# A DeltaNet mixer whose block inverse is held as 64x64 diagonal blocks until its last level

## The chip, the cores and the metric

The kernel runs on the 8 cores of one Trainium2 chip. Every core runs the same program on its own data and writes 64 of the 512 output rows. The metric is the device time in microseconds of the slowest core.

## The reference

Two layers over a sequence of 512 tokens of width 1024: a gated DeltaNet mixer, then sliding-window attention, each followed by an MLP and a gated embedding. The change is inside the DeltaNet mixer. For each of its 8 heads the sequence is cut into chunks of 64 tokens, and a unit lower-triangular 64x64 matrix of each chunk is solved against a right-hand side:

```python
lower = jnp.where(strict, jnp.einsum("bhncd,bhnkd->bhnck", k_beta, k) * decay, 0.0)
a_mat = lower + jnp.eye(CHUNK, dtype=jnp.float32)
sol = lax.linalg.triangular_solve(a_mat, rhs, left_side=True, lower=True, unit_diagonal=True)
...
v_new = u_n - jnp.einsum("bhcd,bhde->bhce", w_n, state)
o = jnp.einsum("bhcd,bhde->bhce", q_n, state) + jnp.einsum("bhck,bhke->bhce", a_n, v_new)
state = state * jnp.exp(gl_n)[..., None, None] + jnp.einsum("bhcd,bhce->bhde", k_n, v_new)
```

The kernel uses tiles of 128 tokens in place of chunks of 64. That is the same recurrence with a 128x128 unit lower-triangular matrix per tile.

## The kernel before

Every core computes the whole mixer for the 512 tokens that end at its own 64, and only the last 128 rows afterwards. The mixer is a software pipeline over the 8 heads, written out by hand per engine. `steps()` gives ten steps. In step i the head `p` = i+1 is projected, the head `a` = i gets its Gram matrices and the inverses of its 16x16 diagonal blocks, the inverse of the head `c` = i-1 grows from 16x16 blocks to the whole 128x128 triangle, and the head `b` = i-2 walks its recurrence over four tiles. `dn_step_pe`, `dn_step_act`, `dn_step_dve` and `dn_step_pool` hold the order of one step on TensorE, ScalarE, VectorE and GpSimd. On TensorE the calls `fill(n)` put projection matmuls (lines 199 to 205) between the dependent pieces.

The inverse. VectorE inverts the 32 diagonal blocks of 16x16 of all four tiles at once (`pairs_inverse`, `blocks_inverse`, `blocks_out`, lines 1087 to 1114), after a round trip through DRAM has brought them to one block a partition (`lower_sp`). SyncE writes the results and their transposes into `invD`, an image of 128x128 tiles in DRAM with zeros elsewhere, and reads it back as whole tiles into `inv` and `invT` (`blocks_sp`, lines 614 and 617). Then come NL = 3 levels, for blocks of 16, 32 and 64. At each level and for each of the four tiles:

- `lower(i)` (line 870): TensorE multiplies the strict lower part `lowT` with `inv`, four fp32 matmuls 128x128x128. The profile shows two records for each of them, so x8.
- `masked(i)` (line 1067): VectorE multiplies the 128x512 result by `maskLev` into `tMask`.
- `corner(i)` (lines 884 and 887): TensorE multiplies by the inverse again, four matmuls. The last level uses line 887, with the operands swapped, which gives the transpose.
- `grown(i)` (line 1074): VectorE adds the result to `inv`, and at the last level writes the sum to `solT`.
- `inv_tr(i)` (line 897), after levels 0 and 1: four TensorE transposes of `inv`, one record each, which ScalarE copies to `invT` (`inverse`, line 978).

The recurrence of head `b` goes `solve(n)` (line 813), `solved(n)` (DVE, line 1020), `update(n)` (lines 822, 825), `advance(n)` (lines 1028, 1030, 1035), `walk(n)` (lines 798, 800), `residual(n)` (line 1013). Its last part goes through `tail` and gives the normed output, which `out_tr` (line 911) transposes. `queries_tr` (line 736) waits for line 1035.

Outside the mixer, line 1458 sums pairs of rows in the second MLP by a 128x128 by 128x64 fp32 matmul, between the weight matmuls of line 199, whose results go in turn to the upper and the lower 64 partitions of PSUM. Lines 1634 and 1642 belong to the attention: transposes of 64 rows, and scores over 64 rows with 128 stationary and 128 moving columns. Line 499 makes cumulative sums of the gates, with 32 moving columns.

GpSimd prepares the constants at the start (`consts_pool`): after the zero images it raises `blank_ok`, on which SyncE fills `invD` with zeros, then it makes `maskLev`. Its next work is `prep_pool`, a part of the split of the weights (line 190).

Of the kernel before, what the change touches and what calls it, by code (L numbers as in the profile page):

```python
# [15 lines left out]
F32 = mybir.dt.float32  # L16
# [83 lines left out]
def hybrid_trunk(nc, x, x_own, p_own, pos_own, prev_bias, panels, gate_w, cols_a, conv_cols, dn_a_log, dn_dt_bias,  # L100
                 kv_bias, q_bias, out_bias, sink_cols, norm_final, out):
    ctx = ExitStack()
    with ctx:
# [127 lines left out]
        maskLev = sbd("maskLev", [P, len(LEVELS), P])  # L231
# [65 lines left out]
        BROW = B16 * (P + 1)  # L297
        lowBlk = sbd("lowBlk", [P, B16 * (B16 + 1)])
# [4 lines left out]
        invD = nc.dram_tensor("inv_blocks", [2, NB, BROW], F32, kind="Internal")  # L303
# [9 lines left out]
        def consts_pool(pool):  # L313
# [15 lines left out]
            for m in (maskIncl, maskLow, maskLev):  # L329
                g.memset(m[:], 1.0)  # L330
# [10 lines left out]
            g.memset(blk[:, 1, 0:B16 * B16:B16 + 1], 1.0)  # L341
            pool.drain()
            pool.sem_inc(blank_ok, 1)
            for i, b in enumerate(LEVELS):
                n = P // (2 * b)
                v = maskLev[:, i, :].rearrange("p (a b) -> p a b", b=2 * b)
                keep(v, -b, [[-2 * b, n], [0, 2 * b]], 1)
                keep(v, 2 * b - 1, [[2 * b, n], [0, 2 * b]], -1)
                keep(v, b - 1, [[0, n], [-1, 2 * b]], 0)

# [158 lines left out]
        gA, decT, decC = (t4(work[:, i, :]) for i in (4, 5, 7))  # L509
        lowF = [work[:, 6, :], work[:, 9, :]]  # L510
# [85 lines left out]
        def diagonal(d):  # L596
            return d[:, :, 0:B16 * P].rearrange("w b (r c) -> b w r c", c=P)[:, :, :, 0:B16]
# [9 lines left out]
        def blocks_sp(sp, a):  # L607

            sp.wait_ge(blk_ok, a + 1)
            for w in range(2):  # L610
                if a:

                    sp.wait_ge(blk_in[w], 16 * a)
                sp.dma_start(diagonal(invD.ap())[:, w], blk[0:NB, w, 0:B16 * B16].rearrange("b (r c) -> b r c", c=B16)).then_inc(blk_out[w], 16)
            for w, dst in enumerate((inv[a % 2], invT[a % 2])):
                sp.wait_ge(blk_out[w], 16 * a + 16)
                sp.dma_start(dst, whole(invD.ap())[:, w]).then_inc(blk_in[w], 16)

        def dn_sp(sp):
            sp.wait_ge(blank_ok, 1)  # L620
            for w in range(2):
                sp.dma_start(invD.ap()[w].rearrange("b r -> (b r)").rearrange("(p c) -> p c", p=P), terms[:]).then_inc(blank_out, 16)
# [148 lines left out]

        VTR = 1
# [4 lines left out]
        def dn_step_pe(pe, b, c, a, p, out0=None, out_limits=(0, 0)):  # L777
# [82 lines left out]
            def lower(i):  # L860
                if c is None:
                    return
                if i == 0:
                    pe.wait_ge(blk_in[0], 16 * c + 16)
# [3 lines left out]
                else:  # L868
                    pe.wait_ge(x_ok, NL * c + i)
                per_tile(lambda t: nc.tensor.matmul(bank[BY][:, rng(t)], lowT[c % 2][:, t, :], inv[c % 2][:, t, :],  # L870
                                                    start=True, stop=True)).then_inc(t_done, 1)

            def corner(i):
# [5 lines left out]
                else:  # L879
                    if a is not None:  # L880
                        pe.wait_ge(att_ok, a + 1)
                    pe.wait_ge(blk_in[1], 16 * c + 16)
                if i < NL - 1:
                    per_tile(lambda t: nc.tensor.matmul(bank[BX][:, rng(t)], invT[c % 2][:, t, :], tMask[:, t, :],  # L884
                                                        start=True, stop=True)).then_inc(p_done, 1)
                else:
                    per_tile(lambda t: nc.tensor.matmul(bank[BX][:, rng(t)], tMask[:, t, :], invT[c % 2][:, t, :],
                                                        start=True, stop=True)).then_inc(p_done, 1)

            def inv_tr(i):  # L890
# [6 lines left out]
                per_tile(lambda t: nc.tensor.transpose(bank[BZ][:, rng(t)], inv[c % 2][:, t, :], ident[:])).then_inc(xtr_done, 1)  # L897
# [60 lines left out]
        def dn_step_act(act, b, c, a, p, pieces):  # L958
# [15 lines left out]
            def inverse(i):  # L974
# [3 lines left out]
                c_.copy(invT[c % 2], t4(bank[BZ])).then_inc(xtr_ok, 1)  # L978
# [25 lines left out]
        def dn_step_dve(dve, b, c, a, p, pieces):  # L1004
# [58 lines left out]
            def masked(i):  # L1063
# [3 lines left out]
                tt(tMask, t4(bank[BY]), bm(maskLev[:, i, :]), ALU.mult).then_inc(t_ok, 1)  # L1067
# [897 lines left out]
```

## Time and profile before

| | us |
|---|---|
| median of 3 runs | 604.49 |
| lowest and highest run | 602.96, 615.53 |
| the profiled execution, its own time | 602.72 |
| its span on the slowest core (core 4) | 601.0 |
| spans of the eight cores | 592.5 to 601.0 |

The page of the slowest core, its first two parts. The digits are busy tenths in 40 equal slices of the span, of 15 us each:

```profile
PE 510.2 (85%) x2452; PEld 329.5 (55%) x2452; DVE 256.0 (43%) x639; ACT 162.9 (27%) x409; POOL 155.8 (26%) x214
PE   0398869898989898986967999999998958999972
PEld 0367768787878787865643444444444333444420
DVE  0355666877878787677343000000012352110123
PEclk9999979999999999999796999999999968999998
DMA  7930424242324242426897999999998847999981
```

PE is the matmul side of TensorE and PEld its weight loads, which overlap it. DVE is VectorE, ACT ScalarE, POOL GpSimd, SP SyncE. The mixer is the stretch from about 30 to 322 us (slices 2 to 21). After it come the first MLP, the attention at about 460 to 505 us and the second MLP.

### The profile page before, as it was taken

The page shows a single profiled execution, that of the slowest core. Times are in us where ns is not written, and L with a number is a line of the kernel's source. Part 1 is how long each engine was busy: PE and PEld are TensorE (multiplying, and loading weights), DVE is VectorE, ACT ScalarE, POOL GpSimd, SP SyncE. Part 2 cuts the span into 40 slices and gives each one's busy share as a digit, 9 for nine tenths or more (in the row PEclk, how much of TensorE's full clock was granted, in tenths as well). Part 3 has the DMA queues.
Part 4 walks back from the last instruction along what each step waited for, and adds up shares of the span by engine and source line. Part 5 has one row for each costly group of instructions (what it writes and reads, how often), then busy time and mean ns, then how long its engine had stood idle before and what let it go on. Part 6 is the DMA issues. An engine that isn't in the chain of part 4 may idle for free.

```text
span 601.0 us, 7086 instructions; the slowest of 8 cores (592.5 to 601.0 us)
## 1 busy us (share of the span) xinstructions
PE 510.2 (85%) x2452; PEld 329.5 (55%) x2452; DVE 256.0 (43%) x639; ACT 162.9 (27%) x409; POOL 155.8 (26%) x214
## 2 busy tenths in 40 slices
PE   0398869898989898986967999999998958999972
PEld 0367768787878787865643444444444333444420
DVE  0355666877878787677343000000012352110123
ACT  3576524444444443331002000000022032100022
POOL 2527754655555556450001000000001100000000
PEclk9999979999999999999796999999999968999998
DMA  7930424242324242426897999999998847999981
GB/s 194 313 134 1 160 57 142 61 140 62 139 59 143 58 142 58 143 63 212 268 339 274 268 320 334 301 285 310 290 279 280 271 149 192 344 306 339 330 302 25
DMA packets 58195, 121.48 MB, mean 202 GB/s; under 512 B 17648, under 2 KB 30064, under 8 KB 58160
## 3 DMA queue, kind: packets, MB, share of 16 engines
q1 hardware_dynamic: 58160, 121.03, 64.0%
q8 instruction: 20, 0.33, 0.2%
q14 instruction: 15, 0.12, 0.1%
HBM read 117.60 MB, written 3.41 MB: 201 GB/s over the span
## 4 chain that ended last, share of the span: by engine, by line
issue 50%; PE 23%; DVE 15%; DVEq 4%; POOL 2%; ACT 2%; POOLq 1%; DMA 1%; ACTq 0%; SPq 0%
PE psum L199 3%; PE psum L870 3%; PE psum L203 3%; PE psum L205 3%; PE psum L204 3%; DVEq L1106 2%; DVE terms L1104 2%; DVE wL L181 2%; PE psum L884 2%; PE psum L822 1%; DVE half L1107 1%; DVE blk L1107 1%; PE psum L389 1%; PE psum L798 1%; DVE xScaled L1074 1%
## 5 line engine op out<-in xcount | busy, mean ns | idle before, releaser
L199 PE MATMUL psum<-wRawMore,X 128*64 128x512 f32 (+1 forms) x256 | 90.3, 611 | 0.6 <-ACT X L1337 0.3
L1372 POOL TENSOR_TENSOR rs<-ms,small 128x1 f32<-128x1 f32 (+1 forms) x6 | 3.2, 541 | 263.9 <-DVE ms L1365 263.9
L199 PEld LDWEIGHTS psum<-wRawMore,X 128*64 128x64 f32 (+1 forms) x256 | 33.9, 165 | 45.6 <-issue 43.8
L203 PE MATMUL psum<-aH,wH 128*128 128x512 f32 x128 | 55.2, 431 | 0.0
L707 POOL TENSOR_TENSOR tapsQV<-tapsQV 128x128 f32<-128x128 f32 (+3 forms) x48 | 44.5, 941 | 36.2 <-ACT tapsQV L696 33.9
L199 PE MATMUL psum<-wRawMore,Y 128*128 128x512 f32 (+1 forms) x144 | 48.5, 595 | 2.5 <-DMA wRawMore<-in_panels 2.5
L205 PE MATMUL psum<-aL,wH 128*128 128x512 f32 x128 | 50.4, 394 | 0.0
L204 PE MATMUL psum<-aH,wL 128*128 128x512 f32 x128 | 50.0, 391 | 0.0
L707 POOL TENSOR_TENSOR tapsK<-tapsK 128x511 f32<-128x511 f32 (+2 forms) x24 | 35.3, 1486 | 38.0 <-ACT tapsK L696 36.9
L1508 DVE TENSOR_SCALAR hid<-psum 128x512 f32<-128x512 f32 x8 | 5.5, 691 | 92.3 <-PE psum L199 92.3
L199 PE MATMUL psum<-wRaw,X 128*128 128x512 f32 (+1 forms) x112 | 42.0, 595 | 0.0
L199 PE MATMUL psum<-wRaw,Y 128*128 128x512 f32 (+1 forms) x112 | 37.8, 595 | 0.3 <-DMA wRaw<-in_panels 0.3
L696 ACT ACTIVATE tapsQV<-psum,convCols 128x128 f32<-128x128 f32 (+2 forms) x64 | 28.3, 528 | 31.1 <-DVE work L729 31.1
L199 PEld LDWEIGHTS psum<-wRawMore,Y 128*128 128x128 f32 (+1 forms) x144 | 19.8, 163 | 29.7 <-issue 25.9
L199 PE MATMUL psum<-aX,wRaw 128*128 128x132 f32 (+1 forms) x256 | 34.8, 281 | 0.0
L199 PEld LDWEIGHTS psum<-aX,wRaw 128*128 128x128 f32 x256 | 33.0, 196 | 0.9
L1518 ACT ACTIVATE Y<-psum 128x512 f32<-128x512 f32 x8 | 4.8, 597 | 97.3 <-PE psum L1462 97.3
L389 PE MATMUL psum<-ident,xScaled 128*128 128x128 f32 x32 | 6.2, 375 | 24.7 <-ACT xScaled L363 24.7
L205 PEld LDWEIGHTS psum<-aL,wH 128*128 128x128 f32 x128 | 24.0, 188 | 5.4
L181 DVE TENSOR_TENSOR wL<-wRaw,wH 128x384 fp32r<-128x384 f32 (+1 forms) x28 | 25.1, 896 | 3.9 <-ACT wH L171 3.6
L199 PEld LDWEIGHTS psum<-wRaw,X 128*128 128x128 f32 (+1 forms) x112 | 15.8, 164 | 19.8 <-issue 19.4
L199 PEld LDWEIGHTS psum<-wRaw,Y 128*128 128x128 f32 (+1 forms) x112 | 15.4, 164 | 20.1 <-issue 18.7
(265 smaller groups left out, 890.8 us busy)
## 6 DMA issues: line engine op xcount, KB each, us to landing
wRaw<-in_panels SPq DMA_DIRECT2D x104, 512.0 KB, 6.9
wRawMore<-in_panels SPq DMA_DIRECT2D x104, 512.0 KB, 9.1
work<-in_x SPq DMA_DIRECT2D x4, 512.0 KB, 7.6
low_blocks<-work SPq DMA_DIRECT2D x8, 256.0 KB, 2.3
xScaled<-inv_blocks SPq DMA_DIRECT2D x8, 256.0 KB, 3.1
inv<-inv_blocks SPq DMA_DIRECT2D x8, 256.0 KB, 2.9
inv_blocks<-terms SPq DMA_DIRECT2D x2, 258.0 KB, 11.6
h<-in_x_own SPq DMA_DIRECT2D x1, 512.0 KB, 19.5
```

The lines of the kernel that those rows point to most:

```text
L181: last = nc.vector.tensor_tensor(wL[:, n % NS, a:b], raw(n)[:, c + a:c + b], wH[:, n % NS, a:b].bitcast(F32), ALU.subtract)
L199: return nc.tensor.matmul(o, x, w, start=first, stop=last)
L203: nc.tensor.matmul(o, wh, xh, start=first, stop=False)
L204: nc.tensor.matmul(o, wl, xh, start=False, stop=False)
L205: return nc.tensor.matmul(o, wh, xl, start=False, stop=last)
L389: last = nc.tensor.transpose(bank[b][:, rng(t)], xScaled[:, t, rng(k)], ident[:])
L696: last = nc.scalar.activation(o, i, ACT.Copy, scale=convW[:, CONV - 1 - c, bass.ds(b * HEADS_A + h, 1)])
L707: return g.tensor_tensor(taps[:, o, c], taps[:, o, c], taps[:, i, c], ALU.add)
L870: per_tile(lambda t: nc.tensor.matmul(bank[BY][:, rng(t)], lowT[c % 2][:, t, :], inv[c % 2][:, t, :], start=True, stop=True)).then_inc(t_d ...
L884: per_tile(lambda t: nc.tensor.matmul(bank[BX][:, rng(t)], invT[c % 2][:, t, :], tMask[:, t, :], start=True, stop=True)).then_inc(p_done, 1)
L1104: tt(tm[:, q], left[:, q].unsqueeze(1).to_broadcast([NB, m, m, m]), right[:, q].unsqueeze(2).to_broadcast([NB, m, m, m]), ALU.mult)
L1106: dve.drain()
```

## The change

At the levels 16 and 32 the inverse has nothing outside the two 64x64 blocks on the diagonal of a tile. The new kernel keeps only these: `inv` and `invT` are 128 partitions by 64 columns a tile (256 columns for the four), the rows 0 to 63 holding the first block and 64 to 127 the second. What changes:

- `invD` has rows of 64 in place of 128, and is read back by four transfers a head in place of two (`half_tiles`).
- `lower` and `corner` at levels 0 and 1 are eight fp32 matmuls 64x64x64 (`per_block`), in turn on rows and output partitions 0 to 63 and 64 to 127, in place of four of 128x128x128. At the last level they are four of 64x64x64.
- `inv_tr` is eight fp32 matmuls 64x64x64 with the identity, in place of four transposes.
- `masked` and `grown` work on 128x256 at levels 0 and 1. At the last level both are copies of 64x256, and `grown` writes only the corner of `solT`.
- ScalarE's `inverse(1)` writes the two diagonal blocks of `solT` in two copies of 64x256. The remaining blocks of `solT` are set to zero once at the start by GpSimd.
- GpSimd now waits for the first transposes of the input (`x_tr`) before it clears these blocks and raises `blank_ok`. It builds the masks for two levels and packs them in two copies.

```diff
+        NG = len(LEVELS) - 1
+        maskFull = sbd("maskFull", [P, NG, P])
+        maskLev = sbd("maskLev", [P, NG, CH])
+        blockOf = [slice(0, CH), slice(CH, P)]
...
+        CROW = B16 * (CH + 1)
...
-        invD = nc.dram_tensor("inv_blocks", [2, NB, BROW], F32, kind="Internal")
+        invD = nc.dram_tensor("inv_blocks", [2, NB, CROW], F32, kind="Internal")
...
             g.memset(blk[:, 1, 0:B16 * B16:B16 + 1], 1.0)
+
+            pool.wait_ge(x_tr, KT)
             pool.drain()
+            for buf in solT:
+                g.memset(buf[CH:P, :, 0:CH], 0.0)
+                pool.drain()
             pool.sem_inc(blank_ok, 1)
-            for i, b in enumerate(LEVELS):
+            for i, b in enumerate(LEVELS[:NG]):
...
+            for r in blockOf:
+                g.tensor_copy(maskLev[r], maskFull[r, :, r])
+                pool.drain()
...
-        inv2 = sbd("inv2", [P, 2, S])
-        inv = [t4(xScaled[:, 1, 0:S]), t4(inv2[:, 0, :])]
-        invT = [t4(xScaled[:, 2, 0:S]), t4(inv2[:, 1, :])]
-        decM, tMask = xScaled[:, 1, S:S + P], t4(xScaled[:, 2, S:])
+        inv2 = sbd("inv2", [P, 2, NT * CH])
+        CS = NT * CH
+        inv = [c4(xScaled[:, 1, 0:CS]), c4(inv2[:, 0, :])]
+        invT = [c4(xScaled[:, 2, 0:CS]), c4(inv2[:, 1, :])]
+        decM, tMask = xScaled[:, 1, S:S + P], c4(xScaled[:, 2, S:S + CS])
+        compact = [c4(bank[i][:, 0:CS]) for i in range(8)]
...
+        def half_tiles(w, h):
+            d = invD.ap()[w].rearrange("(t h j) r -> t h (j r)", t=NT, h=2)[:, h, 0:CH * CH]
+            return d.rearrange("t (p c) -> p t c", c=CH)
...
             for w, dst in enumerate((inv[a % 2], invT[a % 2])):
                 sp.wait_ge(blk_out[w], 16 * a + 16)
-                sp.dma_start(dst, whole(invD.ap())[:, w]).then_inc(blk_in[w], 16)
+                for h, r in enumerate(blockOf):
+                    sp.dma_start(dst[r], half_tiles(w, h)).then_inc(blk_in[w], 16)
...
+        def per_block(fn):
+            for t in range(NT):
+                for r in blockOf:
+                    last = fn(t, r)
+            return last
...
-                per_tile(lambda t: nc.tensor.matmul(bank[BY][:, rng(t)], lowT[c % 2][:, t, :], inv[c % 2][:, t, :],
-                                                    start=True, stop=True)).then_inc(t_done, 1)
+                if i < NG:
+                    per_block(lambda t, r: nc.tensor.matmul(compact[BY][r, t], lowT[c % 2][r, t, r], inv[c % 2][r, t],
+                                                            start=True, stop=True)).then_inc(t_done, 1)
+                else:
+                    r0, r1 = blockOf
+                    per_tile(lambda t: nc.tensor.matmul(compact[BY][r1, t], lowT[c % 2][r0, t, r1], inv[c % 2][r0, t],
+                                                        start=True, stop=True)).then_inc(t_done, 1)
...
-                if i < NL - 1:
-                    per_tile(lambda t: nc.tensor.matmul(bank[BX][:, rng(t)], invT[c % 2][:, t, :], tMask[:, t, :],
-                                                        start=True, stop=True)).then_inc(p_done, 1)
+                if i < NG:
+                    per_block(lambda t, r: nc.tensor.matmul(compact[BX][r, t], inverse_tr(i, r, t), tMask[r, t],
+                                                            start=True, stop=True)).then_inc(p_done, 1)
                 else:
-                    per_tile(lambda t: nc.tensor.matmul(bank[BX][:, rng(t)], tMask[:, t, :], invT[c % 2][:, t, :],
+                    r0, r1 = blockOf
+                    per_tile(lambda t: nc.tensor.matmul(compact[BX][r0, t], tMask[r1, t], inverse_tr(i, r1, t),
                                                         start=True, stop=True)).then_inc(p_done, 1)
...
-                per_tile(lambda t: nc.tensor.transpose(bank[BZ][:, rng(t)], inv[c % 2][:, t, :], ident[:])).then_inc(xtr_done, 1)
+                per_block(lambda t, r: nc.tensor.matmul(compact[BZ][r, t], inv[c % 2][r, t], ident[r, r],
+                                                        start=True, stop=True)).then_inc(xtr_done, 1)
...
-                c_.copy(invT[c % 2], t4(bank[BZ])).then_inc(xtr_ok, 1)
+                if i < NG - 1:
+                    c_.copy(invT[c % 2], compact[BZ]).then_inc(xtr_ok, 1)
+                else:
+                    r0, r1 = blockOf
+                    c_.copy(solT[c % 2][r1, :, r1], compact[BZ][r1])
+                    c_.copy(solT[c % 2][r0, :, r0], compact[BZ][r0]).then_inc(xtr_ok, 1)
...
-                tt(tMask, t4(bank[BY]), bm(maskLev[:, i, :]), ALU.mult).then_inc(t_ok, 1)
+                if i < NG:
+                    tt(tMask, compact[BY], maskLev[:, i, :].unsqueeze(1).to_broadcast([P, NT, CH]), ALU.mult).then_inc(t_ok, 1)
+                else:
+                    v.tensor_copy(tMask[blockOf[1]], compact[BY][blockOf[1]]).then_inc(t_ok, 1)
...
-                src, dst = (inv[c % 2], inv[c % 2]) if i < NL - 1 else (invT[c % 2], solT[c % 2])
-                tt(dst, src, t4(bank[BX]), ALU.add).then_inc(x_ok, 1)
+                if i < NG:
+                    tt(inv[c % 2], inv[c % 2], compact[BX], ALU.add).then_inc(x_ok, 1)
+                else:
+                    r0, r1 = blockOf
+                    v.tensor_copy(solT[c % 2][r0, :, r1], compact[BX][r0]).then_inc(x_ok, 1)
```

## Rows read from the trace of the kernel before

**Rows 1.** Windows: length, busy us of each engine, granted clock, DMA share, GB/s
```profile
169.30:199.50 30.20, 27.89 (x191) 24.76 (x191) 24.24 (x61) 13.04 (x36) 17.03 (x18) 1.00 0.33 100
285.00:305.90 20.90, 17.49 (x89) 12.93 (x88) 9.11 (x26) 1.90 (x5) 0.56 (x1) 0.84 0.90 279
322.00:460.00 138.00, 137.28 (x352) 62.92 (x352) 13.21 (x28) 11.98 (x29) 1.83 (x6) 0.98 0.95 294
```

**Rows 2.** Timeline of PE, step 4: start, length, line, output<-inputs, shape, count, [idle<-releaser]
```profile
174.09 0.49 PE L822 MATMUL psum<-vNew,kDec 128*128 128x128 f32 x2 [0.55 <-DVE vNew L1020]
...
189.62 1.05 PE L870 MATMUL psum<-inv,work 128*128 128x128 f32 x8
...
195.89 0.33 PE L736 MATMUL psum<-ident,qk 128*128 128x128 f32 x1 [0.93 <-DVE oTok L1035]
...
199.22 0.33 PE L911 MATMUL psum<-ident,oTok 128*128 128x128 f32 x1 [0.83 <-DVE oTok L1054]
```

**Rows 3.** Timeline of DVE in the same step
```profile
173.69 0.34 DVE L1020 TENSOR_SCALAR vNew<-psum,cK 128x128 f32<-128x128 f32 x1
...
185.65 0.35 DVE L1030 SCALAR_TENSOR_TENSOR state<-state,hc,psum 128x128 f32<-128x128 f32 x1 [0.69 <-PE psum L822]
...
190.71 0.69 DVE L1067 TENSOR_TENSOR xScaled<-psum,maskLev 128x512 f32<-128x512 f32 x1
```

**Rows 4.** The chain that ended last, in order of time: start, length, what
```profile
175.57 0.89 PE psum L870 x8
```

**Rows 5.** Timeline of PE, four transposes of a tile and the next matmul
```profile
277.91 0.60 PE L897 MATMUL psum<-ident,xScaled 128*128 128x128 f32 x4
278.34 0.39 PE L825 MATMUL psum<-vNew,work 128*128 128x128 f32 x2
```

**Rows 6.** Timeline of PE in the attention, matmuls over 64 rows
```profile
482.98 0.46 PE L1634 MATMUL psum<-ident,qRot 64*128 64x64 f32 x4
484.00 0.72 PE L1642 MATMUL psum<-kTr,qTr 64*128 64x128 f32 x8 [0.55 <-ACT qTr L1677]
```

**Rows 7.** Timeline of PE at the start, three matmuls (x2) with 32 moving columns
```profile
50.44 0.39 PE L499 MATMUL psum<-gt,maskLow 128*128 128x32 f32 x2
50.66 0.39 PE L499 MATMUL psum<-gt,ones 128*128 128x32 f32 x2
```

**Rows 8.** Timeline of PE in the second MLP
```profile
562.64 1.10 PE L1458 MATMUL psum<-pairSum,hid 128*128 128x64 f32 x8
563.67 1.94 PE L199 MATMUL psum<-wRaw,X 128*64 128x512 f32 x8
565.44 1.94 PE L199 MATMUL psum<-wRaw,Y 128*64 128x512 f32 x8
567.31 1.10 PE L1458 MATMUL psum<-pairSum,hid 128*128 128x64 f32 x8
...
583.05 5.39 PE L199 MATMUL psum<-wRawMore,X 128*64 128x512 f32 x24 [0.28 <-ACT X L1337]
```

**Rows 9.** Groups of DVE, 109.7 to 259 us, by form: busy us, mean ns, idle
```profile
L1067 DVE TENSOR_TENSOR xScaled<-psum,maskLev 128x512 f32<-128x512 f32 x15 | 10.3, 685 | 1.2 <-PE psum L870 1.2
L1137 DVE TENSOR_TENSOR work<-psum,xScaled 128x128 f32<-128x128 f32 x5 | 1.4, 281 | 0.0
```

**Rows 10.** SP's queue before step 4 (timeline), and the page's DMA issues: KB, us to landing
```profile
167.64 0.94 SPq L617 DMA_DIRECT2D inv<-inv_blocks  x2
...
xScaled<-inv_blocks SPq DMA_DIRECT2D x8, 256.0 KB, 3.1
```

**Rows 11.** Timelines of POOL and PE at the start of the first head
```profile
25.82 3.71 POOL L318 TENSOR_SCALAR_AFFINE_SELECT maskLev<-maskLev 128x128 f32<-128x128 f32 x9 [0.17 <-issue]
33.78 1.51 POOL L190 TENSOR_TENSOR wL<-wRaw,wH 128x256 fp32r<-128x256 f32 x1 [4.25 <-ACT wH L171]
...
24.75 6.15 PE L389 MATMUL psum<-ident,xScaled 128*128 128x128 f32 x32 [24.75 <-ACT xScaled L363]
39.07 0.48 PE L203 MATMUL psum<-aH,wH 128*128 128x512 f32 x1
```

More of the change, by code:

```diff
@@ L328, in consts_pool @@
             g.memset(ones[:], 1.0).then_inc(freq_ok, 1)
-            for m in (maskIncl, maskLow, maskLev):
+            for m in (maskIncl, maskLow, maskFull):
                 g.memset(m[:], 1.0)
@@ L509, in hybrid_trunk, with c4 @@
         gA, decT, decC = (t4(work[:, i, :]) for i in (4, 5, 7))
+        def c4(buf):
+            return buf.rearrange("p (t c) -> p t c", t=NT)
         lowF = [work[:, 6, :], work[:, 9, :]]
@@ L591, in bm, with diagonal @@
             return mask.unsqueeze(1).to_broadcast([P, NT, P])
+        def half_tiles(w, h):
+            d = invD.ap()[w].rearrange("(t h j) r -> t h (j r)", t=NT, h=2)[:, h, 0:CH * CH]
+            return d.rearrange("t (p c) -> p t c", c=CH)
         def whole(d):
             return d.rearrange("w (t b) r -> w t (b r)", t=NT)[:, :, 0:P * P].rearrange("w t (p c) -> p w t c", c=P)
-        def diagonal(d):
-            return d[:, :, 0:B16 * P].rearrange("w b (r c) -> b w r c", c=P)[:, :, :, 0:B16]
+        def diagonal(d, width=P):
+            return d[:, :, 0:B16 * width].rearrange("w b (r c) -> b w r c", c=width)[:, :, :, 0:B16]
         def lower_sp(sp, a):
@@ L611, in blocks_sp @@
                 if a:
-                    sp.wait_ge(blk_in[w], 16 * a)
-                sp.dma_start(diagonal(invD.ap())[:, w], blk[0:NB, w, 0:B16 * B16].rearrange("b (r c) -> b r c", c=B16)).then_inc(blk_out[w], 16)
+                    sp.wait_ge(blk_in[w], 32 * a)
+                sp.dma_start(diagonal(invD.ap(), CH)[:, w], blk[0:NB, w, 0:B16 * B16].rearrange("b (r c) -> b r c", c=B16)).then_inc(blk_out[w], 16)
             for w, dst in enumerate((inv[a % 2], invT[a % 2])):
                 sp.wait_ge(blk_out[w], 16 * a + 16)
-                sp.dma_start(dst, whole(invD.ap())[:, w]).then_inc(blk_in[w], 16)
+                for h, r in enumerate(blockOf):
+                    sp.dma_start(dst[r], half_tiles(w, h)).then_inc(blk_in[w], 16)
         def dn_sp(sp):
@@ L621, in dn_sp @@
             for w in range(2):
-                sp.dma_start(invD.ap()[w].rearrange("b r -> (b r)").rearrange("(p c) -> p c", p=P), terms[:]).then_inc(blank_out, 16)
+                sp.dma_start(invD.ap()[w].rearrange("b r -> (b r)").rearrange("(p c) -> p c", p=P), terms[:, 0:NB * CROW // P]).then_inc(blank_out, 16)
             sp.wait_ge(blank_out, 32)
@@ L863, in lower @@
                 if i == 0:
-                    pe.wait_ge(blk_in[0], 16 * c + 16)
+                    pe.wait_ge(blk_in[0], 32 * c + 32)
                     if a is not None:
@@ L869, in lower, with inverse_tr @@
                     pe.wait_ge(x_ok, NL * c + i)
-                per_tile(lambda t: nc.tensor.matmul(bank[BY][:, rng(t)], lowT[c % 2][:, t, :], inv[c % 2][:, t, :],
-                                                    start=True, stop=True)).then_inc(t_done, 1)
+                if i < NG:
[5 more added lines that the diff above has]
+                                                        start=True, stop=True)).then_inc(t_done, 1)
+            def inverse_tr(i, r, t):
+                return invT[c % 2][r, t] if i < NG else solT[c % 2][r, t, r]
             def corner(i):
```

5 lines of the change are left out of this document (2 added, 3 removed).

## The prediction

> **What bounds the kernel now.** I read the windows first, step by step, then the timelines of TensorE and VectorE in one step, then the chain. In step 4 of the mixer (30.2 us) TensorE is busy 27.9 us and VectorE 24.2 us, and the DMA queues a third of the time [rows 1]. Six steps have this form (i = 1 to 6). TensorE waits only three times in step 4, always for VectorE: 0.55 us for the first `vNew`, 0.93 and 0.83 us for `oTok`, 2.3 us together [rows 2]. So the step is no stretch of one engine. From 174.1 us (first `update`) to 185.5 us TensorE works without a gap and VectorE waits for it, the last time before 185.65 [rows 2, 3]. From there the chain goes over VectorE to the next step's first `vNew`. At `masked(2)` both are near: `lower(2)` begins at 189.62 and takes 0.89 us, and VectorE takes its result at 190.71 [rows 2 to 4]. Before 185.5 us a microsecond of TensorE counts in full, up to `lower(2)` it counts too, behind `lower(2)` it falls into the waits of 0.93, 0.83 and 0.55 us. After the mixer TensorE is busy 137.3 of 138 us in the first MLP [rows 1], so what the mixer gains or loses shifts everything behind it; the loads start as the mixer frees their buffers and shift with it.
>
> **TensorE's groups.** A group of four 128x128x128 products (8 records) takes 0.89 us [rows 4], 0.111 us a record. Four transposes take 0.43 us [rows 5], 0.11 us each. For 64x64x64 there is no row. The nearest:
> - 64 rows, 128 stationary and 128 moving columns: 8 records, 7 intervals in 0.72 less the last one's length of about 0.27, so 0.064 us a record. Transposes of 64 rows with 64 moving columns: three intervals in 0.46 less 0.22, 0.08 us with the entry in it [rows 6]. Half or a quarter of the work a record does not come out at a half or a quarter of the time.
> - 128 rows and 32 moving columns: two records from 50.44 to 50.66, so 0.11 us each [rows 7]. Fewer moving columns alone save nothing.
>
> I take 0.06 us a record, because the rows over 64 rows are the nearest. A group of eight blocks is 16 records: g = 0.96 us. A group of the last level is 8 records: s = 0.48 us. The bounds are 0.11 us a record (g 1.78, s 0.89) and 0.028 (g 0.45, s 0.45, the last level being in one quadrant; a quarter of the columns' work at the rate of rows 4, with the two quadrants side by side).
>
> So `lower` and `corner` at two levels cost 0.96 for 0.89 (+0.07, four times), `inv_tr` 0.96 for 0.43 (+0.53, twice), the last level 0.48 for 0.89 (-0.41, twice). That the matmuls do a quarter of the arithmetic brings nothing on the first four.
>
> **The way in and out of the small form.** In the second MLP a group in the full 128x128 form stands between matmuls that go to 64 partitions each. From 562.64 to 567.31 us, 4.67 us, there are 8 records of line 1458 and 16 of line 199. In a long run line 199 gives 24 records in 5.39 us less the last one's 0.64, eleven intervals of pairs, 0.43 us a pair [rows 8]. Without loss the stretch would be 8 x 0.111 + 8 x 0.43 = 4.33 us. So one excursion between the forms costs 0.34 us. Looked at from its ends (1.03 for 0.89, and 1.87 for 1.72 us in the last group of line 199) it is 0.14 and 0.15 us, 0.29 together. I take e = 0.3 for both changes of an excursion. A step has seven: `lower(0)`, `corner(0)`, `lower(1)`, `inv_tr(0)`, `corner(1)`, `lower(2)` with `inv_tr(1)`, and `corner(2)`. Bounds 0 and 0.34.
>
> The Trainium skill has a rule for this (TensorEngine Tiling, Key Properties): a change of the tiling mode drains the engine, while different tiles may load weights and multiply in parallel. The first half agrees with the 0.3 us of rows 8 and speaks against this change; by the second half alone the groups would be shorter than mine, which is rival 2.
>
> **The sum for a step.** Up to the `update` that VectorE waits for before 185.65 us: three groups and three excursions, 3 x (0.07 + 0.3) = 1.11 us. From there to the end of `lower(2)`: `inv_tr(0)` 0.53 + 0.3, `corner(1)` 0.07 + 0.3, `lower(2)` -0.41 + 0.15, together 0.94 us. Behind it `inv_tr(1)` and `corner(2)` add 0.53 + 0.15 - 0.41 + 0.3 = 0.57 us, under waits of 2.3 us. VectorE: 128x512 out of PSUM takes 0.685, 128x128 takes 0.281 us [rows 9], so 256 columns 0.41 and 0.27 us less an operation, six a step. Only `masked(2)` and `grown(2)` lie in the part that VectorE sets (-0.54 us); the gains at levels 0 and 1 lie beside TensorE. The waits left are 2.3 - 0.57 - 0.54 = 1.2 us, above zero. A step is thus 1.11 + 0.94 - 0.54 = +1.5 us.
>
> Steps 1 to 6 give 9.0 us. Step 7 has out-projection matmuls as its filling and the same order: 1.5. In step 8 (285 to 305.9 us, clock 0.84 [rows 1]) there is little filling, so everything is on the chain: TensorE 4 x 0.07 + 2 x 0.53 - 2 x 0.41 + 7 x 0.3 = +2.6, VectorE 6 x -0.27 = -1.6, so +1.0. Sum: +11.5 us.
>
> **Edits at nothing.** SyncE issues four reads of the inverse in place of two. The two take 0.94 us from 167.64 [rows 10], and `lower(0)` comes at 175.57 [rows 4]. With twice the issue time and the same 3.1 us to landing [rows 10] they are there by 173. SP's queue has nothing behind them until the next head's `low_ok`. If this cover were gone, a late byte would cost as much at `lower(0)`. At the start GpSimd waits for `x_tr`, until 30.9 us. Nine selects take 3.7 us, so the six left take 2.5; two clears and two copies I put at 1.5 more, an estimate from these selects of 0.4 us each. `prep_pool` would start at 35 in place of 33.8 us and end by 36.5; its reader is the matmul at 39.07 [rows 11]. The clearing of `invD` starts some 6 us later, and SP has nothing else to do until the first head's `low_ok`. ScalarE's second `inverse` is two copies for one, and it idles before it. None of these is on a path.
>
> **Rivals.**
> 1. *A record costs 0.11 us, whatever its size.* For: rows 7. Against: rows 6, half of that over 64 rows. The step is, in general, 5g + s + 5.5e - 5.4 us, which gives 8.9 + 0.9 + 1.65 - 5.4 = +6 us, over seven steps +42: 645 us.
> 2. *The quadrants work side by side and nothing limits the issue.* With g = s = 0.45 and e = 0.3 a step is -1.05 us, and VectorE's savings of 1.1 us in its part allow it: -7 us, 596. For: line 199's halves run in pairs at 0.43 us, the time of one [rows 8]. Against: rows 6. It decides when g is below 0.66 us, where the step's sum is zero if s is 0.45.
> 3. *The same without the price of an excursion.* TensorE would save 1.3 us before the `update`, and behind it VectorE's 1.07 us is the limit: -2.4 us a step, -17 us, 586. Against: the 0.34 us of rows 8, though these are between other forms. For: the blocks have only half the columns to load.
> 4. *Middle prices*, g 0.8 and e 0.2: a step is 4.0 + 0.45 + 1.1 - 5.4 = +0.15 us, which comes out at no change to +5, 604 to 608.
> 5. *The excursions cost more*, since here rows and columns change together: e = 0.6 adds 1.65 us a step, 12 more in all: 626.
>
> The Trainium skill's tiling page (TensorEngine Tiling, Theoretical Speedup) puts packing at up to twice the rate for a small dimension. That is rival 2 or 3; no row here shows it for 64x64.
>
> **How the numbers follow.** The profiled execution took 602.7 us, 0.3% under the median of 604.5. With +11.5 us it is 614.2; I give 614. Chances: forecast 0.44 (611 to 617), rival 1 0.08, rival 2 0.15, rival 3 0.07, rival 4 0.14, rival 5 0.12. A measurement of this kernel tells about 2% (12 us) from no change. The forecast lies on that edge: of its 0.44 I give 0.22 to each side. Faster: rival 3, 0.07. Slower: 0.22 + 0.08 + 0.12 = 0.42. Within: 0.22 + 0.15 + 0.14 = 0.51. The range from 596 to 626 leaves out rivals 1 and 3 and half of what lies at its ends.
>
> **What the profile after would show.** The 16 records of `lower(0)` from first to last start in about 0.9 us and the next group 0.15 us late; 0.4 us would be rival 2, 1.7 rival 1. `inv_tr` twice as long as before. The full steps 31.7 us long, TensorE's waits for `oTok` down by half, VectorE busy 1.6 us a step less. If these waits vanish, the price behind `lower(2)` is on the path too and the forecast is too low. If the clock in the steps falls below 1.00, or TensorE waits for the inverse read from DRAM, something is at work that is not in the sum.

## The result: 0.5% faster, where 1.6% slower was forecast

Over 16 runs each the new kernel takes 600.71 us in the median (597.52 to 612.06), the kernel before, measured beside it, 604.02 us (601.02 to 615.53). The ratio is 0.9951, with a 95% interval of 0.9931 to 0.9971. So it is faster by a little more than the measurement's uncertainty, and far from a difference of 2%. In some executions of any kernel the cores of one die (0 to 3 or 4 to 7) show a lower granted clock and take longer: ratios and intervals leave such executions out, medians and ranges hold them, and in the table below it touches cores 6 and 7 of e3 behind the mixer and cores 4 and 5 of e6 inside it (clock 0.81). The forecast was 614.0 us; its sign and its size are wrong, and the time lies inside the range from 596 to 626.

The profiled execution took 597.52 us; the cores' spans are 590.0 to 595.8 us. The page after, of core 0:

```profile
span 595.8 us, 8008 instructions; the slowest of 8 cores (590.0 to 595.8 us)
PE 507.6 (85%) x2900; PEld 315.2 (53%) x2900; DVE 247.8 (42%) x639; ACT 162.5 (27%) x417; POOL 156.1 (26%) x215
PE   0598769898989898977867999999998958999982
DVE  0455665778787878577333000000012352101133
PEclk9999969899999999999786999999999978999998
```

TensorE has 448 records more and is busy 2.6 us less. VectorE is busy 8 us less. The clock has a digit 6 in slice 6 where the page before has 7, and an 8 in slice 8 where it has 9.

**TensorE in step 4 after** (timeline of PE, core 0), against [rows 2, 4]:

```profile
174.69 0.49 PE L851 MATMUL psum<-vNew,kDec 128*128 128x128 f32 x2 [0.57 <-DVE vNew L1064]
...
176.10 0.68 PE L900 MATMUL psum<-inv,work 64*64 64x64 f32 x16
...
179.43 0.68 PE L921 MATMUL psum<-xScaled,inv 64*64 64x64 f32 x16
...
184.85 0.68 PE L900 MATMUL psum<-inv,work 64*64 64x64 f32 x16
185.46 0.49 PE L851 MATMUL psum<-vNew,kDec 128*128 128x128 f32 x2
185.88 0.68 PE L935 MATMUL psum<-ident,inv 64*64 64x64 f32 x16
...
192.94 0.68 PE L925 MATMUL psum<-xScaled 64*64 64x64 f32 x8
193.55 0.66 PE L944 MATMUL psum<-ident,work 128*128 128x128 f32 x4
...
196.19 0.33 PE L759 MATMUL psum<-ident,qk 128*128 128x128 f32 x1 [1.06 <-DVE oTok L1079]
...
199.52 0.33 PE L950 MATMUL psum<-ident,oTok 128*128 128x128 f32 x1 [0.84 <-DVE oTok L1098]
```

The 16 records of a group take 0.68 us with the last one's length, and from 184.85 to the next instruction are 0.61 us. I had put 0.96 us and a part of the excursion there. The waits for `oTok` are not down by half: 1.06 and 0.84 us, for 0.93 and 0.83 [rows 2]. TensorE never waits for the inverse read from DRAM (no wait at 176.10). The starts of single records in `lower(0)` of the same core, in us:

```
176.104 176.111 | 176.211 176.218 | 176.269 176.276 | 176.328 176.334
176.386 176.393 | 176.444 176.451 | 176.503 176.509 | 176.561 176.568 | next matmul (line 203) 176.716
```

The two quadrants start 0.007 us apart, and a pair every 0.058 us. So 0.058 us is the price of a pair, not of a record, and a group is 8 x 0.058 = 0.46 us. What is left of the 0.61 us, 0.15, is the way in and out of the small form as far as it lies behind the group's first record; 0.10 us more lie ahead of it (0.205 us from the matmul before, where two full matmuls are 0.11 apart).

**Where the time went.** The table holds one profiled execution of each kernel. A step begins with its first `decay` matmul. The first five columns are medians over steps 2 to 6 and all eight cores: the time from that begin to the first and the third `update` on TensorE, to the last `solve`, to VectorE's `masked(2)` and to its last operation on `oTok`. The sixth is the mean length of such a step. Then come means over the cores: step 2, steps 7 and 8 together, step 9, the end of the program; and how long a core showed 1.2 GHz up to the end of step 9. e1 to e8 are the experiments below.

| us | update(0) | update(2) | solve(3) | masked(2) | oTok | step | step 2 | steps 7+8 | step 9 | end | at 1.2 GHz |
|---|---|---|---|---|---|---|---|---|---|---|---|
| before | 4.76 | 15.90 | 19.29 | 21.38 | 29.56 | 29.90 | 29.55 | 46.67 | 14.10 | 597.1 | 21.7 |
| after | 4.77 | 15.54 | 19.31 | 21.18 | 29.39 | 29.70 | 29.87 | 43.46 | 15.59 | 593.3 | 27.3 |
| e1 | 4.77 | 16.37 | 20.71 | 22.44 | 30.36 | 30.64 | 30.15 | 46.53 | 17.07 | 601.5 | 29.6 |
| e2 | 4.77 | 14.84 | 18.97 | 20.85 | 29.09 | 29.36 | 29.59 | 44.51 | 16.37 | 594.7 | 34.5 |
| e3 | 4.77 | 15.90 | 19.29 | 21.47 | 29.57 | 29.89 | 29.67 | 45.89 | 14.77 | 598.5 | 25.7 |
| e4 | 5.07 | 15.82 | 19.60 | 21.34 | 29.38 | 30.03 | 29.80 | 44.99 | 15.76 | 598.1 | 30.9 |
| e5 | 4.77 | 15.53 | 19.31 | 21.18 | 29.25 | 29.53 | 29.05 | 43.14 | 13.86 | 589.2 | 4.9 |
| e6 | 4.77 | 14.84 | 18.32 | 20.85 | 29.05 | 29.57 | 29.38 | 43.11 | 13.66 | 589.3 | 2.9 |
| e7 | 4.76 | 15.90 | 19.29 | 21.38 | 29.56 | 29.85 | 29.36 | 45.71 | 14.25 | 595.4 | 6.7 |
| e8 | 4.04 | 14.63 | 18.40 | 20.12 | 28.25 | 28.53 | 28.78 | 42.39 | 15.63 | 580.7 | 22.1 |

The marks inside a full step repeat within a few hundredths where TensorE's work is the same (`update(2)` at 15.90 us in before, e3 and e7). The ends do not: the experiments ran on two chips (e1 to e4, e5 to e8), and beside them the kernel before ends at 599.2 and 599.0 us (mean over the cores and the executions that enter the ratios) and not at 597.1. Ends of different rows are therefore compared only to about 2 us.

Before to after, the mean end moves by -3.8 us. Parts: the four steps 3 to 6 -1.3, steps 7 and 8 -3.2, step 0 +0.6, step 1 -0.3, step 2 +0.3, step 9 +1.5, the start -0.3, what follows the mixer -1.0. A full step gives hardly anything; the steps with little filling give nearly everything; and steps 0, 2 and 9 take some back. Step 0 has no inverse that grows, so nothing of the change on TensorE runs in it, and it varies by as much between executions (26.5 us before, 27.0 in e3).

**VectorE at the start of step 4.** The kernel before (timelines of DVE and of POOL, core 4, from the last operation on `oTok` to `vNew`), ahead of [rows 3]:

```profile
168.82 0.29 DVE L1054 TENSOR_SCALAR oTok<-oTok,os 128x128 f32<-128x128 f32 x1
169.02 0.68 DVE L1074 TENSOR_TENSOR xScaled<-xScaled,psum 128x512 f32<-128x512 f32 x1
...
170.60 1.35 DVE L181 TENSOR_TENSOR wL<-wRaw,wH 128x384 fp32r<-128x384 f32 x1
172.05 1.07 DVE L1117 COPY hc<-gate 128x24 f32<-128x24 f32 x1
...
173.27 0.17 DVE L1121 TENSOR_SCALAR st<-st 128x4 f32<-128x4 f32 x1
```

```profile
169.04 4.04 POOL L707 TENSOR_TENSOR tapsQV<-tapsQV 128x511 f32<-128x511 f32 x3 [0.32 <-ACT tapsQV L696]
```

and the new one (timelines of DVE and of POOL, core 0):

```profile
169.42 0.29 DVE L1098 TENSOR_SCALAR oTok<-oTok,os 128x128 f32<-128x128 f32 x1
169.62 0.41 DVE L1124 COPY xScaled<-psum 64x256 f32<-64x256 f32 x1
...
170.94 0.54 DVE L181 TENSOR_TENSOR wL<-wRaw,wH 128x384 fp32r<-128x384 f32 x1
171.56 1.08 DVE L1167 COPY hc<-gate 128x24 f32<-128x24 f32 x1
...
172.79 1.25 DVE L1171 TENSOR_SCALAR st<-st 128x4 f32<-128x4 f32 x1
...
174.29 0.34 DVE L1064 TENSOR_SCALAR vNew<-psum,cK 128x128 f32<-128x128 f32 x1
...
191.11 0.43 DVE L1114 COPY xScaled<-psum 64x256 f32<-64x256 f32 x1
```

```profile
169.64 4.38 POOL L730 TENSOR_TENSOR tapsQV<-tapsQV 128x511 f32<-128x511 f32 x3 [0.32 <-ACT tapsQV L719]
```

`grown(2)` fell from 0.68 to 0.41 us. But an operation on four columns, 0.17 us long before, now takes 1.25 and ends at 174.04, 0.02 us after GpSimd's three adds do (174.02). From `oTok` to `vNew` are 4.87 us in both kernels (168.82 to 173.69, 169.42 to 174.29). Something is stretched beside the adds in the kernel before too, only another operation: the one on 384 columns takes 1.35 us there and 0.54 now. The two together, 1.35 + 0.17 and 0.54 + 1.25, grew by 0.27 us, which is what `grown(2)` saved. The adds themselves take 4.38 us for 4.04. The starts of steps 3 and 6 show the same exchange; at the start of step 5 it is 1.55 + 0.17 and 0.59 + 1.25 us.

### The profile page after: what moved, and what is told of

Same layout as the page of the kernel before. It is cut to its first block, busy times and chain, and to the rows that moved or that the text cites. A ratio compares the mean times of both kernels' runs of the same rounds, so it can differ in the third digit from the quotient of the medians.

```text
span 595.8 us, 8008 instructions; the slowest of 8 cores (590.0 to 595.8 us)
## 1 busy us (share of the span) xinstructions
PE 507.6 (85%) x2900; PEld 315.2 (53%) x2900; DVE 247.8 (42%) x639; ACT 162.5 (27%) x417; POOL 156.1 (26%) x215
## 4 chain that ended last, share of the span: by engine, by line
issue 49%; PE 26%; DVE 14%; DVEq 3%; POOL 2%; ACT 2%; POOLq 1%; DMA 1%; ACTq 0%; SPq 0%
PE psum L203 4%; PE psum L199 4%; PE psum L205 3%; PE psum L204 3%; DVE terms L1154 3%; PE psum L900 2%; PE psum L851 2%; PE psum L921 2%; DVEq L1156 2%; PE psum L827 1%; DVE wL L181 1%; PE psum L842 1%; DVE st L1171 1%; PE psum L403 1%; DVE half L1157 1%
## 5 line engine op out<-in xcount | busy, mean ns | idle before, releaser
L203 PEld LDWEIGHTS psum<-aH,wH 128*128 128x128 f32 x128 | 24.1, 188 | 4.1
L204 PEld LDWEIGHTS psum<-aH,wL 128*128 128x128 f32 x128 | 24.2, 189 | 2.9
```

The source lines that it names most:

```text
L203: nc.tensor.matmul(o, wh, xh, start=first, stop=False)
L204: nc.tensor.matmul(o, wl, xh, start=False, stop=False)
```

## The experiments

The comparison of times is coarse in these batches (the kernel before itself spread from 603.9 to 612.65 us in the first), and none of them holds the new kernel as it is. So I read the experiments mainly by the table of marks.

**e1: the quadrants one after the other.** Tells the price of a record from that of a pair.

```diff
-            for t in range(NT):
-                for r in blockOf:
+            for r in blockOf:
+                for t in range(NT):
                     last = fn(t, r)
```

> The new kernel with the loops of per_block exchanged: all four tiles on the upper quadrant first, then all four on the lower one, same matmuls, same results. Theory A (what made the groups short is that neighbouring matmuls stand in different quadrants and run in pairs): a group of 16 records goes from 0.46 to about 0.95 us, 0.06 us a record; per full step +0.5 us at lower(0), corner(0), lower(1), inv_tr(0) and corner(1), +2.4 us, over seven to eight steps +17 to +19 us against the new kernel, so about 2.5 to 3% slower than the kernel before. Rival (a small matmul is short by itself, the order does not matter): no change against the new kernel, ratio to the kernel before 0.995.

Measured: 616.55 us in the median of 4 (before 610.3), the profiled one 608.22. The same timeline of PE, step 4 of core 3:

```profile
178.04 0.96 PE L900 MATMUL psum<-inv,work 64*64 64x64 f32 x16
178.93 0.50 PE L203 MATMUL psum<-aH,wH 128*128 128x512 f32 x1
```

0.89 us from the group's start to the next matmul, for 0.61. Starts of records in one quadrant are 0.058 us apart; the loads of the second quadrant run ahead, so some of its records fall between the first's, and the group is 0.74 us without its way out (178.039 to 178.783), not twice 0.46. Three groups make `update(2)` 0.83 us later (3 x 0.28 = 0.84), a step 0.94 us longer, the mean end 8.2 us later. So the order alone turns a mean end 3.8 us under that of the kernel before into one 4.4 us over it. My expectation of the step (+2.4 us) was two and a half times too large, since I had counted two full quadrants in a row.

**e2: one excursion less.** `update(2)`, a full matmul, stood between two small groups.

```diff
-            lower(1)
             update(2)
+            lower(1)
             inv_tr(0)
```

> The new kernel with update(2) on TensorE moved in front of lower(1), so that lower(1) and inv_tr(0) stand side by side in the small form: six excursions a step in place of seven. Theory A (an excursion costs 0.3 us and lies on the path before update(2)): VectorE gets its state 0.3 to 0.7 us earlier in a step, a full step is 0.3 us shorter, 2 us in all, ratio to the kernel before about 0.992. Rival (the change of form costs nothing when the weights are small): no change, 0.995.

Measured: 608.5 us in the median of 5, the profiled one 600.02. Timeline of PE, core 1:

```profile
183.17 0.38 PE L851 MATMUL psum<-vNew,kDec 128*128 128x128 f32 x2
183.49 0.68 PE L900 MATMUL psum<-inv,work 64*64 64x64 f32 x16
184.00 0.63 PE L935 MATMUL psum<-ident,inv 64*64 64x64 f32 x16
184.56 0.50 PE L203 MATMUL psum<-aH,wH 128*128 128x512 f32 x1
```

From the first group's start to the matmul behind the second are 1.07 us: twice 0.46 plus 0.15, so between the groups nothing is lost. The edit also changes the order, but the saving can be read from TensorE alone: from the last matmul ahead of the three pieces to the first behind them are 1.61 us (182.95 to 184.56), and 1.96 us in the new kernel (184.53 to 186.49), 0.35 less. The step is 0.34 us shorter (29.70 to 29.36), near the price e = 0.3 of the forecast. The mean end did not follow (594.7 for 593.3): steps 7 to 9 are 1.8 us longer, and these cores were at 1.2 GHz for 34.5 us, for 27.3. What of this the new order brought isn't shown.

**e3 and e4: VectorE's part alone, and without it.** e3 is the kernel before with narrow `masked` and `grown`, which leaves half of the inverse out; e4 is the new one with 512 columns and, at the last level, a second copy in `grown`.

```diff
 # e3, on the kernel before
-                tt(tMask, t4(bank[BY]), bm(maskLev[:, i, :]), ALU.mult).then_inc(t_ok, 1)
+                if i < NL - 1:
+                    tt(tMask[:, :, 0:CH], t4(bank[BY])[:, :, 0:CH], maskLev[:, i, 0:CH].unsqueeze(1).to_broadcast([P, NT, CH]), ALU.mult).then_inc(t_ok, 1)
+                else:
+                    v.tensor_copy(tMask[CH:P, :, 0:CH], t4(bank[BY])[CH:P, :, 0:CH]).then_inc(t_ok, 1)
...
 # e4, on the new kernel
-                    tt(inv[c % 2], inv[c % 2], compact[BX], ALU.add).then_inc(x_ok, 1)
+                    tt(wideInv[c % 2], wideInv[c % 2], bank[BX], ALU.add).then_inc(x_ok, 1)
...
+                    v.tensor_copy(wideMask[r0, CS:S], bank[BX][r0, CS:S])
```

> The kernel before with nothing changed but VectorE's six operations on the inverse, which take 256 columns (levels 0 and 1) or 64x256 (last level) in place of 512; half of the inverse is left out of the computation. Theory A (VectorE's savings at levels 0 and 1 end in waits for TensorE, since solve(3) and lower(2) come just as VectorE is ready): a full step shortens by at most 0.2 us, the whole by 2 us or less, mostly in the steps 7 and 8, ratio 0.996 to 0.999. Rival B (the gain of the new kernel is VectorE's): the full 0.54 to 0.8 us a step, 4 to 6 us, ratio 0.990 to 0.993.

> The new kernel with VectorE's operations on the inverse as wide as before (512 columns, of which 256 are used; at the last level one more copy of 64x256 in grown). Results unchanged. Theory A: the full steps hardly grow (0.0 to 0.2 us a step), since VectorE had 0.7 us of wait before solve(3); steps 7 and 8 grow by 1 us each at most; ratio to the kernel before 0.995 to 0.998. Rival B (VectorE sets the step): +0.5 to 0.8 us a step, 4 to 6 us more, ratio 1.002 to 1.006.

Measured: e3 612.11 us, ratio to the kernel before 1.0006 (0.9850 to 1.0162); e4 607.58 us, 0.9998 (0.9891 to 1.0105). Both intervals hold what either theory expected, so the marks decide. e3 at the start of step 4 (timeline of DVE, core 6, and of POOL):

```profile
167.19 0.29 DVE L1054 TENSOR_SCALAR oTok<-oTok,os 128x128 f32<-128x128 f32 x1
167.40 0.41 DVE L1080 COPY xScaled<-psum 64x256 f32<-64x256 f32 x1
...
170.57 1.25 DVE L1127 TENSOR_SCALAR st<-st 128x4 f32<-128x4 f32 x1
172.07 0.35 DVE L1020 TENSOR_SCALAR vNew<-psum,cK 128x128 f32<-128x128 f32 x1
```

```profile
167.42 4.38 POOL L707 TENSOR_TENSOR tapsQV<-tapsQV 128x511 f32<-128x511 f32 x3 [0.32 <-ACT tapsQV L696]
```

TensorE's work is that of before, and still `st` is stretched to 1.25 us and `vNew` comes 4.88 us after `oTok` (the median over cores and steps is 4.87 before, 4.88 in e3 and after). The step is 29.89 us, for 29.90. So VectorE's 0.27 us an operation is worth nothing in a full step of the kernel before.

e4 does not confirm this for the new kernel. Its median step is 29.89 us for 29.90, but step by step it has +0.3, +1.8, -0.7 and +0.3 us in steps 3 to 6, the same on all cores, and its mean step is 30.03 us for 29.70. `vNew` comes 5.18 us after `oTok` in the median, for 4.88. Even in the kernel before, whose `grown(2)` ends only 0.06 us sooner than e4's two copies, it comes after 4.87. So what a change of VectorE's time is worth beside GpSimd's adds can't be read from its size: a saving of 0.27 us gave nothing, and an end 0.06 us later than before's goes with a `vNew` 0.31 us later. Why step 4 in particular is 1.8 us longer stays open.

In steps 7 and 8 both show the saving: e3 -0.8 us against before, e4 +1.5 against after. In step 8 GpSimd has 0.6 us of work in 20.9 [rows 1].

**e5 and e7: the clock.** Both kernels with matmuls of constants into free PSUM banks in steps 0, 1, 7, 8 and 9, where TensorE waits; their results are not read.

```diff
+                if c is None:
+                    busy(1, P)
...
+            def busy(n, width, to=BY):
+                for _ in range(n):
+                    nc.tensor.matmul(bank[to][:, 0:width].rearrange("p (n c) -> p n c", c=P), ident[:], ident[:].unsqueeze(1).to_broadcast([P, width // P, P]), start=True, stop=True)
...
+                if a is not None and p is None:
+                    busy(4, S)
+                elif a is None and c is not None:
+                    busy(2, S // 2)
+                elif c is None:
+                    busy(2, S)
...
+                    busy(5 if c is None else 2, S, BS)
```

> The new kernel with extra fp32 matmuls on TensorE whose results nobody reads, put in front of waits that are there anyway: 5 of 128x512 before keys_tr in step 0 and 2 in step 1, 4 of 128x512 before out_tr in step 7, 2 of 128x256 in step 8, 2 of 128x512 in step 9, and one of 128x128 before each walk and solve of step 9. Theory C (the new kernel loses part of its gain to the granted clock: the stretch at 1.2 GHz around 101 to 109 us is there on all 8 cores and was there on 3 of 8 before, and one at 296 to 303 us is new): with TensorE busy the half clock in the mixer goes from 27 us a core to under 20, steps 2, 8 and 9 shorten together by 2 to 4 us, ratio to the kernel before 0.985 to 0.992. Rival D (those stretches lie where TensorE waits anyway and cost nothing): the clock rises and the steps 2, 8 and 9 stay within 0.5 us.

> The kernel before with the same extra matmuls as e5. Theory C: it gains too, since it has 22 us of half clock a core in the mixer, but less than the new kernel; the distance between the two busy kernels is 1 to 3 us more than the 3 us between the two as they are, nearly all of it in steps 2, 8 and 9. Rival D: no change of the distance.

Measured: e5's profiled execution 595.77 us (median of 4 603.22; no ratio); e7 601.92 us, ratio 0.9936 (0.9914 to 0.9959). Windows of core 3 in step 1 and in the last steps, after (length; busy us of PE, PEld, DVE, ACT, POOL; granted clock; DMA share; GB/s):

```profile
97.90:101.30 3.40, 2.41 (x18) 2.04 (x16) 2.81 (x4) 2.20 (x6) 3.40 (x3) 1.00 0.01 2
101.30:104.70 3.40, 1.91 (x11) 1.94 (x12) 3.28 (x7) 2.19 (x10) 2.39 (x3) 0.79 0.19 24
...
290.00:297.80 7.80, 5.78 (x86) 4.41 (x81) 4.15 (x16) 1.86 (x6) 0.56 (x1) 1.00 1.01 355
297.80:301.20 3.40, 2.93 (x7) 1.90 (x8) 0.64 (x2) 0.00 (x0) 0.00 (x0) 0.50 1.01 243
```

and of e5:

```profile
101.30:104.70 3.40, 2.59 (x18) 1.79 (x17) 3.31 (x7) 2.25 (x11) 2.42 (x3) 1.00 0.18 19
...
297.80:301.20 3.40, 2.87 (x13) 1.83 (x13) 1.47 (x5) 0.00 (x0) 0.00 (x0) 1.00 0.92 286
```

After, the clock falls to 1.2 GHz (0.50) in step 9 behind a stretch in which TensorE was busy 5.8 of 7.8 us, and around the end of step 1 behind 2.4 of 3.4 us; all eight cores have both stretches. Before, three cores had the first of them in step 1 or 2 and none had the one at the start of step 9. With filling the clock stays at 1.00 in these windows, and step 2 is 0.8 us shorter, step 9 1.7 and steps 0 and 1 2.6. I compare the mixer alone, from the first `decay` matmul to the end of the last operation on `oTok`, since what follows it differs between executions. As means over the cores it takes 264.7 us before, 262.2 after, 261.7 in e7 and 256.8 in e5. So the filling takes 3.0 us from the kernel before and 5.5 from the new one. With the clock kept up the change is worth 4.9 us in the mixer; as it is, 2.5. So about 2.5 us of its gain went into the clock, by one execution of each kernel. Single cores of a kernel lie some 2 us around these means, but the parts agree with them: step 9 takes 14.1 us before and 15.6 after, and 14.3 and 13.9 with filling.

**e6: filling and a shorter order.** e5 with e2's order, and `solve(3)` one piece of filling earlier, directly behind `corner(1)`.

```diff
-            lower(1)
             update(2)
+            lower(1)
             inv_tr(0)
...
             walk(3)
             corner(1)
-            fill(1)
             solve(3)
-            fill(1)
+            fill(2)
             lower(2)
```

> e5 with TensorE's order changed inside a step: update(2) before lower(1), so one excursion less, and solve(3) one piece of filling earlier, directly behind corner(1). Theory A (between update(2) and solve(3) TensorE is the path; VectorE waits 0.7 us for solve(3)): a full step is 29.1 to 29.3 us against 29.7 in the new kernel; with theory C the whole is 4 to 8 us under the kernel before. Rival (solve(3) earlier only moves the wait to lower(2)): 29.36 us a step, as in the kernel with one excursion less.

Measured: 602.18 us in the median of 5 against 605.73, lowest 594.32, ratio 0.9884 (0.9796 to 0.9973). It is faster than the kernel before, by the lowest ratio of those that compute the whole result, and its fastest run is below the new kernel's fastest (597.52), though the two were not measured side by side, so this is no proof. The order part disappoints: `solve(3)` starts 0.65 us earlier than in e2 (18.32 for 18.97), but `masked(2)` no earlier (20.85 in both). On the six cores other than 4 and 5 the steps 3 to 6 take 29.34 us in the mean, for 29.31 in e2. The wait moved.

**e8: shorter adds on GpSimd.** GpSimd's adds of the convolution for keys and values, over half of their columns; the other half is left out.

```diff
-                c = slice(lack, S) if b else slice(0, P)
+                c = slice(lack, S // 2) if b else slice(0, P)
```

> The new kernel with GpSimd's three adds of the convolution taps (k and v) over half of their columns; the other half is left out of the computation. Theory E (from masked(2) to the next step's first vNew VectorE's time is set by GpSimd's adds beside it, as single small operations of VectorE last until such an add ends; so the 0.27 us saved at masked(2) and grown(2) do not arrive): a full step shortens by 0.5 to 1.5 us, and the time from masked(2) to the next vNew by most of that. Rival F (VectorE's own work sets it): no change of the step beyond 0.2 us.

Measured: 597.43 us in the median of 4, lowest 588.03, ratio to the kernel before 0.9757 (0.9691 to 0.9823). Timelines of DVE and of POOL, core 0:

```profile
189.03 0.29 DVE L1098 TENSOR_SCALAR oTok<-oTok,os 128x128 f32<-128x128 f32 x1
189.23 0.41 DVE L1124 COPY xScaled<-psum 64x256 f32<-64x256 f32 x1
...
191.37 0.53 DVE L1167 COPY hc<-gate 128x24 f32<-128x24 f32 x1
...
192.04 0.17 DVE L1171 TENSOR_SCALAR st<-st 128x4 f32<-128x4 f32 x1
...
192.47 0.34 DVE L1064 TENSOR_SCALAR vNew<-psum,cK 128x128 f32<-128x128 f32 x1
```

```profile
189.46 2.40 POOL L730 TENSOR_TENSOR tapsQV<-tapsQV 128x255 f32<-128x255 f32 x3 [0.51 <-ACT tapsQV L719]
```

The adds take 2.4 us for 4.4; `st` is back at 0.17 us, and `vNew` comes 3.44 us after `oTok` in place of 4.87 (3.25 for 4.88 in the median). Two operations account for the 1.63 us of the medians: `hc` with 0.53 us for 1.08 and `st` with 0.17 for 1.25. The first `update` is 0.73 us earlier in its step, and the step 1.17 us shorter (28.53 for 29.70). How much of the other 0.44 us comes from the convolution being ready earlier, and how much from VectorE, isn't separated. No part of what this change removed was worth 1.17 us to a full step.

## Why the prediction was wrong, point by point

- **The failed step: the price of a record.** "I take 0.06 us a record, because the rows over 64 rows are the nearest." Per record of one quadrant that is right (0.058 us, e1), but the kernel takes the quadrants in turn, and then it is the price of a pair: g is 0.46 us and not 0.96. That is the price of rival 2 (0.45), which I had at 0.15 and for which the pairs of line 199 [rows 8] spoke. I also misread the rows that I preferred [rows 6]. Line 1642 works on rows 0 to 63 and on rows 64 to 127, four records each, and behind the first of each its single records start at 484.180, 484.291, 484.403 and, between them, at 484.222, 484.334, 484.446 us: two series side by side, each at the 0.11 us of rows 4. Their mean of 0.064 us a record was the price of a pair for 128 columns, halved, and spoke for rival 2. Only the transposes of line 1634, all on one half, were a price for one quadrant. Put into my own sum, 5g + s + 5.5e - 5.4 with 0.46, 0.45 and 0.3, it gives -1.0 us a step in place of +1.5.
- **The excursion.** 0.3 us from [rows 8] held. Single records give 0.25 us (0.10 ahead, 0.15 inside and behind), and 0.10 more where `update(2)` follows, whose second record starts 0.21 us behind its first; e2 gives 0.34 us a step. The Trainium skill (TensorEngine Tiling, Key Properties) has tiles that work independently beside a drain at a change of mode. The traces agree with both: 0.007 us between the quadrants' starts, and 0.3 us an excursion.
- **Up to `update(2)`.** 3 x (0.46 + 0.3 - 0.89) = -0.39 us with the measured price, and the marks show -0.36 (15.90 to 15.54). The form of the sum is right, its size was off by g alone.
- **From there to `lower(2)`.** The working puts `inv_tr(0)` at +0.33 and `corner(1)` at -0.13 with the measured g; the marks show +0.38 from `update(2)` to `solve(3)`. 0.18 us of that are in no term. The starts show where they lie: `update(2)`, between two small groups, holds TensorE for 0.42 us and not 0.22, the transposes had taken 0.36 us before (185.45 to 185.81) and not 0.43, and `corner(1)` 0.81 (187.02 to 187.84) and not 0.89. `lower(2)` and what lies to `masked(2)` give -0.22, where -0.29 would follow.
- **VectorE's -0.54 us on the path: the second failed step.** "Only `masked(2)` and `grown(2)` lie in the part that VectorE sets" was the place, but the saving arrives nowhere in a full step (e3: 29.89 us for 29.90). The operations beside GpSimd's adds grow by what is saved ahead of them (1.35 + 0.17 us before, 0.54 + 1.25 after). My sum had no GpSimd in it: I had read its busy share and not what it does to VectorE. The Trainium skill (SBUF — State Buffer, SBUF: two separate sides) says that the two engines share a pair of ports as a lock: a GpSimd operation, or a VectorE operation in a 2-port mode or with two inputs in SBUF (the latter only against a GpSimd operation that reads SBUF), takes it for the whole instruction, and the other one waits. The 1.25 us of an operation of 0.17, ending 0.02 us after the adds, agrees, and so does e8; the lock itself no run here shows. How the saving at `masked(2)` is lost I infer by the same mechanism (an operation of the small inverse behind it lasts 1.47 us, for 1.41 before), and no run isolates it. Whether VectorE's savings would show under e8's short adds wasn't tried.
- **A step in all.** -1.0 us with the right g, -0.5 without VectorE's term, -0.2 measured. The 0.18 us above are a part of the difference; the rest stays open.
- **Steps 7 and 8.** I had +1.5 and +1.0 us, they gave -3.2, five sixths of what the mean end gained. With the right g the same working for step 8 is 4 x -0.43 + 2 x 0.03 - 2 x 0.44 + 7 x 0.3 - 1.6 = -2.0 us, and step 7 between -1.0 and -0.5: -2.5 to -3.0. That the forms of the sum and the measured -3.2 agree is partly luck: of VectorE's 1.6 us in step 8, e3 shows 0.8 in the two steps together and e4 1.5.
- **The clock.** I had it only among the signs that "something is at work that is not in the sum". It was: steps 0 to 2 and 9 have 5.6 us more at 1.2 GHz a core, and e5 with e7 put their price at about 2.5 us, one execution each.
- **Edits at nothing** held: the inverse is there in time, and the first head begins no later (52.1 us for 52.4).
- **Rivals.** Rival 1 (0.11 us a record) is out by the records of `lower(0)`, rival 3 by e2, rival 5 by the 0.3 us. Rival 4's g of 0.8 us is out too, though its time (604 to 608) lies near. Rival 2 had the mechanism and forecast 596; it lacks the two things that took its gain back, GpSimd's adds and the clock.

## What to carry to other kernels

Small tiles in different quadrants shared the price of one here when they were issued in turn, and each way in and out of the small form cost about 0.3 us: put small groups side by side and alternate their quadrants. Before a price per record is read from a mean, look at the starts of single records and at the partitions they work on: two series may run side by side. A microsecond saved on an engine can be worth nothing where its next operations run beside another engine's; look for one whose time depends on when it starts (0.17 and 1.25 us here) before counting a saving. Where a change leaves TensorE with shorter bursts between waits, read the granted clock of those stretches before and after.

## What was not expected of the hardware

- Two matmuls of 64x64x64 in diagonal quadrants, both into the same PSUM tile, start 0.007 us apart and keep a rate of one pair in 0.058 us; in one quadrant it is one record in 0.058 us.
- A VectorE operation over four columns takes 0.17 us or 1.25 us, depending on when it starts beside GpSimd's adds over 511 columns; and a copy of 24 columns 1.07 us with these adds, 0.53 us beside adds of half the length.
- Copies of 64 partitions by 256 columns out of PSUM take as long (0.41 us) as an operation on 128 partitions by 256 (0.42 us, `masked` at 177.28 in the new kernel).
- Matmuls of constants that nobody reads made both kernels faster: the mixer by 3.0 us before (ratio of the whole 0.9936) and by 5.5 after.
